# Order of the last two projection blocks in the two mixers of a hybrid decoder trunk: values' second half fifth, last heads' queries and keys sixth

## The chip, the cores and the metric

The kernel runs on one core of one Trainium2 chip. The metric is the device time of one execution in microseconds (us), lower is better. "Before" is the median of three runs. Beside it there is one profiled execution, with a trace of every engine: TensorE (PE), VectorE (DVE), ScalarE (ACT), GpSimd (POOL), and SyncE (SP), which issues the weight transfers.

## The reference

Two decoder layers over 256 tokens of width 1024. What the change touches is the token mixer of each layer:

```
proj = h @ w_in
q, k, v = 16 heads of 64 columns each
o_a = forgetting_attention(heads 0..4)
o_b = moba_attention(heads 5..9)          (q, k rotated)
o_c = dilated_attention(heads 10..15)     (q, k rotated)
y  = concat(rmsnorm(o_a), rmsnorm(o_b), rmsnorm(o_c)) * mix_gain
x  = x + y @ w_out
```

With 256 tokens the second mixer is plain causal attention, and the third is one softmax whose exponentials are multiplied by how many of the three windows hold a key. Behind each mixer comes a feed-forward part: a dense SwiGLU of width 3584 in layer 0, the top 2 of 8 experts in layer 1.

## The kernel before, in words

Everything is fp32, and the large products are made of three fp32r products: each weight tile in `raw` is cut into a high part (`cut_hi`, ACT, line 326) and a low part (`cut_lo`, DVE, line 331), and PE adds high by high, high by low and low by high (lines 1080 to 1082). Seven half tiles of cut weights are kept ahead of PE, and six raw tiles ahead of those.

Both mixers run the same code, `mixer(layer)`, written once per engine. The input projection has 24 half products, numbered by a step s from 0 to 23. Four steps make one block of `BLOCKS` (line 83): 512 output columns for both token tiles, in PSUM banks 0 and 1. A block ("qk", b) holds queries and keys of heads 4b to 4b+3, a block ("v", b) the values of heads 8b to 8b+7. At the last step of a block ACT scales and copies the first token tile (line 536) and DVE the second (line 850).

Blocks ("qk", 1) to ("qk", 3) are then rotated: the second token tile on POOL, and the first on DVE at the start of the next step (`rotate`, lines 352 to 357, six small operations).

Between the half products PE does the steps of the attention that the table `STEPS` (line 91) puts behind step s. For four heads b, `turn` transposes queries and keys (L1150), ACT and DVE copy them (L544, L857). Per head, `scores` are two products (L1163, L1164), `logits` add the mask and find the maximum on DVE (L786, L790), `exps` run on ACT (L517), and heads from 10 on are weighted on DVE (L799). `probs` transposes the probabilities (L1177), ACT copies them (L528), and `values` multiplies with v (L1193 to L1195). After every fourth head DVE divides by the row sums (`divide`, L809, L812). After head 11 it also sums the squares of the first two head groups (`sum_outputs`, L822), and at the very end those of the third.

Every engine walks the same steps in order, and does within a step what is its part. On DVE the order within a step is this (shortened):

```
for s in range(max(STEPS) + 1):
    for hh in steps(s, "probs"):
        if hh >= H_FOX + H_MOBA: weight(hh)
    if s % 4 == 0 and 0 < s <= PROJ_HALVES:
        ...  rotate(dve, link, b, 0, rope_by_dve)
    if s < PROJ_HALVES and s % 4 == 3:
        ...  dve.tensor_scalar(dst, src, rstd_x[:, 1:2], ...)
    for b in steps(s, "turn"): ...  dve.tensor_copy(qkT...)
    for hh in steps(s, "scores"): logits(hh)
    for hh in steps(s, "values"):
        if hh % 4 == 3: divide(hh // 4)
        if hh == NH - HB - 1: sum_outputs(0); sum_outputs(1)
    if s < PROJ_HALVES: cut_lo(dve, 2 * n0 + s + CUT_SLOTS)
```

PE does the half product of step s first, and then the attention steps in the order of the table. `turn(b)` waits for both rotations of block b. Steps from 24 on have no half product. When all heads are done, DVE normalizes (L661 to L670, L877), PE transposes the result (L1066), and the output projection begins with line 1080.

Of the kernel before, what the change touches and what calls it, by code (L numbers as in the profile page):

```python
# [79 lines left out]

BLOCKS = (("qk", 0), ("v", 0), ("qk", 1), ("qk", 2), ("qk", 3), ("v", 1))
PROJ_HALVES = 4 * len(BLOCKS)
HB = 4

# [8 lines left out]
         16: [("scores", 6), ("probs", 5), ("values", 4)], 17: [("scores", 7), ("probs", 6), ("values", 5)],  # L95
         18: [("turn", 2), ("probs", 7), ("values", 6)], 19: [("scores", 8), ("scores", 9), ("values", 7)],
         20: [("probs", 8), ("probs", 9), ("scores", 10), ("scores", 11)],
         21: [("turn", 3), ("probs", 10), ("probs", 11)], 22: [("scores", 12), ("scores", 13)],
         23: [("probs", 12), ("probs", 13), ("scores", 14), ("scores", 15)],
         24: [("values", 8), ("values", 9), ("probs", 14), ("probs", 15), ("values", 10), ("values", 11)],  # L100
         25: [("values", 12), ("values", 13), ("values", 14), ("values", 15)]}


def steps(s, kind):
# [26 lines left out]
def hybrid_trunk(nc, a, out):  # L131
    ctx = ExitStack()
    with ctx:
# [174 lines left out]
        def raw_half(m):  # L308
# [3 lines left out]

        split_tiles = [n0 + 2 * beta + half for n0 in MIX0 for beta, (kind, _) in enumerate(BLOCKS) if kind == "qk"
                       for half in range(2)]
# [19 lines left out]
        def block_out(beta, t):  # L334

            kind, b = BLOCKS[beta]
            if kind == "v":
# [28 lines left out]
        def _(sp):  # L366
# [35 lines left out]
            for layer in range(2):  # L402
                n = MIX0[layer]
                for kind, b in BLOCKS:
                    for half in range(2):
# [36 lines left out]
        def _(pool):  # L442
# [5 lines left out]
            for i, name in enumerate(order):  # L448
# [3 lines left out]
                if i in (1, 4):  # L452

                    if i == 1:
                        pool.wait_ge(const_in, 16)
                    for beta, (kind, b) in enumerate(BLOCKS):
                        if kind == "qk" and b:
# [195 lines left out]
        def _(dve):  # L653
# [59 lines left out]
            def mixer(layer):  # L713
# [113 lines left out]
                for s in range(max(STEPS) + 1):  # L827
# [12 lines left out]
                    if s % 4 == 0 and 0 < s <= PROJ_HALVES:  # L840
                        kind, b = BLOCKS[s // 4 - 1]
                        if kind == "qk" and b:
# [576 lines left out]
```

## Time and profile before

| | us |
|---|---|
| median of three runs | 1648.9 (1647.69 to 1649.21) |
| the profiled execution, its own time | 1650.17 |
| its span, first to last instruction | 1648.4 |
| PE busy | 1567.4 (95% of the span) |
| DVE busy | 1254.6 (76%) |
| ACT busy | 1023.0 (62%) |
| POOL busy | 18.7 (1%) |

The profiled execution took 1.27 us more than the median. Its span leaves out 1.8 us around it. PE's busy time counts pipelined matmuls whose ends are modelled, so the starts of its instructions tell more than their durations. The first mixer's projection runs from 20.91 us of the span to 125.69 us, the second's ends at 537.54 us.

### The profile page before, as it was taken

Reading aid. Unit: us, or ns where it says so; the run is one execution under the profiler, and the core shown is the slowest. Engines: PE = TensorE matmul, PEld = TensorE weight load, DVE = VectorE, ACT = ScalarE, POOL = GpSimd, SP = SyncE. Lnnn points to the kernel's source line nnn. Section 1 sums busy time; section 2 is a strip of 40 time slices with the busy share of each in tenths; the row PEclk is TensorE's granted clock in tenths of the full one; section 3 lists DMA queues with packets and bytes.
Section 4 is the critical chain, followed back from the end, with each engine's and each line's share of the span. In section 5 each row is a group of like instructions: output and inputs, shape, how many; then the busy total and the mean of one; then the engine's idle time right before and its main releaser. Section 6 shows DMA issues by size and latency. Waiting matters only on the chain.

```text
span 1648.4 us, 21128 instructions
## 1 busy us (share of the span) xinstructions
PE 1567.4 (95%) x7128; PEld 1198.7 (73%) x7128; DVE 1254.6 (76%) x1544; ACT 1023.0 (62%) x1230; POOL 18.7 (1%) x47
## 2 busy tenths in 40 slices
PE   5997999999899779999999999999999999999994
PEld 4776788887677657777777777777777777777772
DVE  5665754545566579989988988988998998998994
ACT  3453444444345347777777777777776777777782
POOL 0010000000001000000000000000000000000000
PEclk9997999999899779999999999999999999999997
DMA  9441555556333139999999999998998998998980
GB/s 323 142 128 64 190 180 179 184 191 184 102 119 127 64 114 334 359 348 338 366 336 339 364 349 328 361 372 307 363 365 307 369 362 307 370 365 306 369 317 29
DMA packets 197585, 437.75 MB, mean 266 GB/s; under 512 B 10132, under 2 KB 26516, under 8 KB 197396
## 3 DMA queue, kind: packets, MB, share of 16 engines
q1 hardware_dynamic: 196516, 433.31, 74.3%
q0 software_dynamic: 1008, 3.67, 0.6%
q8 instruction: 33, 0.54, 0.1%
q14 instruction: 28, 0.23, 0.0%
HBM read 435.91 MB, written 1.05 MB: 265 GB/s over the span
## 4 chain that ended last, share of the span: by engine, by line
PE 92%; DVE 5%; issue 1%; ACT 1%; SPq 1%; DMA 0%; DVEq 0%; ACTq 0%
PE bank L1080 28%; PE bank L1082 27%; PE bank L1081 27%; PE bank L1316 2%; PE bank L1326 2%; PE bank L1243 2%; DVE w_lo L331 1%; DVE hid L786 1%; PE bank L1177 1%; PE bank L1164 1%; PE bank L1163 1%; PE bank L1195 0%; PE bank L1194 0%; PE bank L1066 0%; DVE hid L799 0%
## 5 line engine op out<-in xcount | busy, mean ns | idle before, releaser
L331 DVE TENSOR_TENSOR w_lo<-raw,w_hi 128x1024 fp32r<-128x1024 f32 x820 | 989.7, 1224 | 235.2 <-ACT w_hi L326 218.5
L326 ACT CAST w_hi<-raw 128x1024 fp32r<-128x1024 f32 x820 | 856.0, 1051 | 417.2 <-PE bank L1082 412.9
L1080 PE MATMUL bank<-w_hi,hT_hi 128*112 128x512 f32 (+1 forms) x1376 | 562.0, 408 | 6.8 <-DVE hT_lo L710 3.4
L1082 PE MATMUL bank<-w_hi,hT_lo 128*112 128x512 f32 (+1 forms) x1376 | 545.6, 396 | 0.0
L1081 PE MATMUL bank<-w_lo,hT_hi 128*112 128x512 f32 (+1 forms) x1376 | 545.1, 396 | 0.0
L1080 PEld LDWEIGHTS bank<-w_hi,hT_hi 128*112 128x112 f32 (+1 forms) x1376 | 249.0, 181 | 94.1 <-issue 17.3
L1082 PEld LDWEIGHTS bank<-w_hi,hT_lo 128*112 128x112 f32 (+1 forms) x1376 | 248.7, 181 | 73.2
L1081 PEld LDWEIGHTS bank<-w_lo,hT_hi 128*112 128x112 f32 (+1 forms) x1376 | 249.4, 181 | 67.1 <-issue 2.0
L1080 PE MATMUL bank<-w_hi,hidT_hi 128*112 128x512 f32 (+1 forms) x560 | 221.6, 396 | 4.1 <-DVE hidT_lo L916 4.1
L1082 PE MATMUL bank<-w_hi,hidT_lo 128*112 128x512 f32 (+1 forms) x560 | 221.5, 396 | 0.0
L1081 PE MATMUL bank<-w_lo,hidT_hi 128*112 128x512 f32 (+1 forms) x560 | 220.9, 394 | 0.0
L1080 PEld LDWEIGHTS bank<-w_hi,hidT_hi 128*112 128x112 f32 (+1 forms) x560 | 99.4, 177 | 35.1 <-DVE hidT_lo L916 4.5
L1081 PEld LDWEIGHTS bank<-w_lo,hidT_hi 128*112 128x112 f32 (+1 forms) x560 | 99.4, 178 | 30.8
L1082 PEld LDWEIGHTS bank<-w_hi,hidT_lo 128*112 128x112 f32 (+1 forms) x560 | 99.3, 177 | 30.7
L1066 PE MATMUL bank<-const,h_tok 128*128 128x128 f32 x96 | 18.5, 363 | 33.8 <-DVE h_tok L680 21.9
L916 DVE TENSOR_TENSOR hidT_lo<-bank,hidT_hi 128x448 fp32r<-128x448 f32 (+1 forms) x70 | 43.6, 631 | 2.7 <-ACT hidT_hi L572 2.7
L565 ACT ACTIVATE hid<-bank 112x512 f32<-112x512 f32 x56 | 33.6, 600 | 18.1 <-PE bank L1082 18.1
L1066 PEld LDWEIGHTS bank<-const,h_tok 128*128 128x128 f32 x96 | 15.6, 190 | 36.2 <-issue 15.3
L470 ACT CAST hT_hi<-bank 128x512 fp32r<-128x512 f32 x24 | 12.5, 595 | 46.0 <-PE bank L1066 46.0
L1243 PEld LDWEIGHTS bank<-const,hid 112*128 112x128 f32 (+1 forms) x280 | 33.1, 140 | 9.1
L572 ACT CAST hidT_hi<-bank 128x448 fp32r<-128x448 f32 (+1 forms) x70 | 36.9, 537 | 3.4 <-PE bank L1243 3.4
L908 DVE TENSOR_TENSOR hid<-hid,bank 112x512 f32<-112x512 f32 x56 | 38.1, 681 | 0.0
(167 smaller groups left out, 718.7 us busy)
## 6 DMA issues: line engine op xcount, KB each, us to landing
raw<-in_l_we SPq DMA_DIRECT2D x336, 1024.0 KB, 5.1
raw<-in_l_w SPq DMA_DIRECT2D x42, 1024.0 KB, 5.1
raw<-in_l_w_in SPq DMA_DIRECT2D x32, 512.0 KB, 6.9
raw<-in_l_w_in SPq DMA_DIRECT2D x8, 1024.0 KB, 5.4
raw<-in_l_w_out SPq DMA_DIRECT2D x8, 1024.0 KB, 5.1
const<-in_const SPq DMA_DIRECT2D x1, 1168.5 KB, 9.0
x_res<-in_x SPq DMA_DIRECT2D x1, 1024.0 KB, 5.0
gain<-in_l_norm_mix POOLq DMA_DIRECT2D x2, 512.0 KB, 6.6
```

The costliest lines, as they stand in the source:

```text
L326: act.copy(w_hi[:, m % CUT_SLOTS, :], raw_half(m)).then_inc(hi_done, 1)
L331: dve.tensor_tensor(w_lo[:, m % CUT_SLOTS, :], raw_half(m), w_hi[:, m % CUT_SLOTS, :].bitcast(F32), ALU.subtract).then_inc(cut_done, 1)
L565: act.activation(hid[0:rows, t, :], bank[t][0:rows, :], ACT.Silu, scale=scale).then_inc(silu_done, 1)
L572: act.copy(hidT_hi[:, t, 0:cols], bank[2 + t][:, 0:cols]).then_inc(hidT_hi_done, 1)
L908: dve.tensor_tensor(hid[0:CAP, t, :], hid[0:CAP, t, :], bank[2 + t][0:CAP, :], ALU.mult).then_inc(hid_done, 1)
L916: dve.tensor_tensor(hidT_lo[:, t, 0:cols], bank[2 + t][:, 0:cols], hidT_hi[:, t, 0:cols].bitcast(F32), ALU.subtract).then_inc(hidT_done, 1)
L1066: ins = pe.transpose(turned(stage, k // 2)[:, c0:c0 + P], h[:, t, k * P:(k + 1) * P], ident)
L1080: pe.matmul(out, a_hi, hi, start=first, stop=False)
L1081: pe.matmul(out, a_hi, lo, start=False, stop=False)
L1082: return pe.matmul(out, a_lo, hi, start=False, stop=last)
L1243: ins = pe.transpose(bank[2 + t][:, c * width:(c + 1) * width], hid[0:width, t, c * P:(c + 1) * P], ident[0:width, 0:width])
L1316: ins = pe.matmul(bank[4 + half][:, k * CAP:(k + 1) * CAP], h[:, t, kk * P:(kk + 1) * P], rows, start=(t == 0), stop=(t == TT - 1))
```

## The change

The last two blocks of the projection change places, and the attention steps from step 21 on are placed anew. `turn(3)` moves from step 21 to step 24. The values of heads 8 to 11 move from step 24 to steps 21 to 23. The scores and probabilities of heads 12 to 15 move behind the last half product, and two steps, 26 and 27, are added. All of it holds for both mixers.

```diff
-BLOCKS = (("qk", 0), ("v", 0), ("qk", 1), ("qk", 2), ("qk", 3), ("v", 1))
+BLOCKS = (("qk", 0), ("v", 0), ("qk", 1), ("qk", 2), ("v", 1), ("qk", 3))
...
-         21: [("turn", 3), ("probs", 10), ("probs", 11)], 22: [("scores", 12), ("scores", 13)],
-         23: [("probs", 12), ("probs", 13), ("scores", 14), ("scores", 15)],
-         24: [("values", 8), ("values", 9), ("probs", 14), ("probs", 15), ("values", 10), ("values", 11)],
-         25: [("values", 12), ("values", 13), ("values", 14), ("values", 15)]}
+         21: [("probs", 10), ("probs", 11), ("values", 8)], 22: [("values", 9), ("values", 10)],
+         23: [("values", 11)], 24: [("turn", 3), ("scores", 12), ("scores", 13)],
+         25: [("probs", 12), ("scores", 14), ("probs", 13), ("scores", 15)],
+         26: [("values", 12), ("values", 13), ("probs", 14), ("probs", 15)],
+         27: [("values", 14), ("values", 15)]}
```

One line is added above the code, so each line number grows by one in the changed kernel.

Before, DVE comes to the rotation of the last block in the middle of the projection: behind the division for heads 4 to 7 (L809, L812) and one cut of weights (L331), and ahead of the logits of head 10 (L786).

```order
L809 RECIPROCAL small<-small 128x2x4
L812 TENSOR_TENSOR work<-bank,small 128x256 x2
L331 TENSOR_TENSOR w_lo<-raw,w_hi 128x1024
L352 TENSOR_TENSOR h_tok<-work,const 128x64
L353 TENSOR_TENSOR h_tok<-work,const 128x64
L354 TENSOR_TENSOR work<-work,const 128x2x4x8
L355 TENSOR_TENSOR work<-work,const 128x2x4x8
L356 TENSOR_TENSOR work<-work,h_tok 128x2x4x8
L357 TENSOR_TENSOR work<-work,h_tok 128x2x4x8
L786 ISA hid,small<-bank,const 128x128
```

In the changed kernel DVE comes to it behind the last half product, with the copy of the last block (L851), the division for heads 8 to 11 (L810, L813), the sums of squares (four of L823) and a cut (L332) ahead of it.

```order
L851 TENSOR_SCALAR work<-bank,small 128x2x256
L810 RECIPROCAL small<-small 128x2x4
L813 TENSOR_TENSOR work<-bank,small 128x256 x2
L823 ISA hid,small<-work 128x320
...
L332 TENSOR_TENSOR w_lo<-raw,w_hi 128x1024
L353 TENSOR_TENSOR h_tok<-work,const 128x64
L354 TENSOR_TENSOR h_tok<-work,const 128x64
L355 TENSOR_TENSOR work<-work,const 128x2x4x8
L356 TENSOR_TENSOR work<-work,const 128x2x4x8
L357 TENSOR_TENSOR work<-work,h_tok 128x2x4x8
L358 TENSOR_TENSOR work<-work,h_tok 128x2x4x8
L858 COPY work<-bank 128x512
```

What moved: the rotation now stands behind four pieces of DVE work that, before, came after it, and the copy of the turned keys (L858) follows it directly.

On PE, this is what followed the last half product before: the probabilities of heads 12 and 13, the scores of heads 14 and 15, values from head 8 on (L1193 to L1195, eight heads in all, of which some rows are left out), with the probabilities of heads 14 and 15 among them, and the transposes of the result (L1066).

```order
L1177 MATMUL bank<-const,hid 128x128 x6
L1163 MATMUL bank<-work 128x128
L1164 MATMUL bank<-work 128x256
...
L1193 MATMUL bank<-work,h_tok 128x64
L1194 MATMUL bank<-work,h_tok 128x64
L1195 MATMUL bank<-work,h_tok 128x64
...
L1177 MATMUL bank<-const,hid 128x128 x6
...
L1195 MATMUL bank<-work,probsT 128x64
L1066 MATMUL bank<-const,h_tok 128x128 x16
```

And this follows it in the changed kernel, from the values of head 11 on: the turn of the last block, the scores of heads 12 and 13, and then probabilities and scores in turns.

```order
L1196 MATMUL bank<-work,h_tok 128x64
L1151 MATMUL bank<-const,work 128x128 x8
L1164 MATMUL bank<-work 128x128
L1165 MATMUL bank<-work 128x256
...
L1178 MATMUL bank<-const,hid 128x128 x3
L1164 MATMUL bank<-work 128x128
L1165 MATMUL bank<-work 128x256
L1178 MATMUL bank<-const,hid 128x128 x3
...
L1178 MATMUL bank<-const,hid 128x128 x6
...
L1067 MATMUL bank<-const,h_tok 128x128 x16
```

What moved: the whole of the last block's attention, from its transposes on, stands behind the last half product, and the values of heads 8 to 11 stand ahead of it. The number of each operation is the same as before.

## Rows read from the trace of the kernel before

**Rows 1.** The page's chain that ended last: shares of the span by engine

```profile
PE 92%; DVE 5%; issue 1%; ACT 1%; SPq 1%; DMA 0%; DVEq 0%; ACTq 0%
```

**Rows 2.** PE's timeline, first mixer: start, us, engine line op, count, [idle before <- releaser]

```profile
61.51 0.48 PE L1163 MATMUL bank<-work 64*128 64x128 f32 x2
...
62.36 0.50 PE L1080 MATMUL bank<-w_hi,hT_hi 128*128 128x512 f32 x1
...
116.30 1.03 PE L1150 MATMUL bank<-const,work 128*128 128x128 f32 x8
...
121.75 0.50 PE L1163 MATMUL bank<-work 64*128 64x128 f32 x4
...
122.61 0.50 PE L1080 MATMUL bank<-w_hi,hT_hi 128*128 128x512 f32 x1
...
125.29 0.40 PE L1082 MATMUL bank<-w_hi,hT_lo 128*128 128x512 f32 x1
126.46 1.23 PE L1177 MATMUL bank<-const,hid 128*128 128x128 f32 x6 [0.77 <-DVE small L799]
...
132.32 1.59 PE L1177 MATMUL bank<-const,hid 128*128 128x128 f32 x6 [2.29 <-DVE small L799]
...
136.16 0.63 PE L1193 MATMUL bank<-work,h_tok 128*128 128x64 f32 x2
...
137.44 0.63 PE L1193 MATMUL bank<-work 128*128 128x64 f32 x2
...
140.85 0.63 PE L1195 MATMUL bank<-work,probsT 128*128 128x64 f32 x2
147.45 3.68 PE L1066 MATMUL bank<-const,h_tok 128*128 128x128 f32 x16 [5.97 <-DVE h_tok L877]
```

**Rows 3.** Windows in the first tail: us, busy PE PEld DVE ACT POOL, PEclk, DMA, GB/s

```profile
130.00:132.00 2.00, 0.03 (x1) 0.00 (x0) 1.93 (x7) 1.48 (x7) 0.00 (x0) 1.00 0.11 40
134.00:136.00 2.00, 2.00 (x12) 2.00 (x11) 0.00 (x0) 0.42 (x1) 0.00 (x0) 0.50 0.00 0
153.00:155.00 2.00, 2.00 (x9) 1.60 (x9) 0.00 (x0) 0.00 (x0) 0.00 (x0) 0.93 0.00 0
```

**Rows 4.** PE's timeline, second mixer: last half product, last values

```profile
537.14 0.40 PE L1082 MATMUL bank<-w_hi,hT_lo 128*128 128x512 f32 x1
...
551.85 0.64 PE L1195 MATMUL bank<-work,probsT 128*128 128x64 f32 x2
```

**Rows 5.** DVE's timeline, first mixer

```profile
112.61 0.22 DVE L352 TENSOR_TENSOR h_tok<-work,const 128x64 f32<-128x64 f32 x1
...
113.91 0.23 DVE L357 TENSOR_TENSOR work<-work,h_tok 128x64 f32<-128x64 f32 x1
...
118.34 0.68 DVE L857 COPY work<-bank 128x512 f32<-128x512 f32 x1
...
122.71 0.29 DVE L786 CUSTOM_DVE_ANT_0 hid<-bank,const 128x128 f32<-128x128 f32 x1 [2.56 <-PE bank L1164]
...
125.64 0.28 DVE L799 CUSTOM_DVE_ANT_0 hid<-hid,const 128x128 f32<-128x128 f32 x1
...
127.00 0.75 DVE L850 TENSOR_SCALAR work<-bank,small 128x512 f32<-128x512 f32 x1
...
130.37 1.22 DVE L331 TENSOR_TENSOR w_lo<-raw,w_hi 128x1024 fp32r<-128x1024 f32 x1
...
136.40 0.20 DVE L809 RECIPROCAL small<-small 128x8 f32<-128x8 f32 x1 [3.45 <-PE bank L1195]
...
139.74 0.08 DVE L822 DVE_READ_ACCUMULATOR2_ANT small<- 128x1 f32 x1
```

**Rows 6.** ACT's timeline, first mixer: exponentials of heads 12 and 13

```profile
123.72 0.40 ACT L517 ACTIVATE hid<-hid,small 128x128 f32<-128x128 f32 x1 [0.75 <-DVE small L790]
...
124.64 0.40 ACT L517 ACTIVATE hid<-hid,small 128x128 f32<-128x128 f32 x1
```

**Rows 7.** POOL's timeline, first mixer: last operation of the last block's rotation

```profile
110.26 0.32 POOL L357 TENSOR_TENSOR work<-work,rope_t 128x64 f32<-128x64 f32 x1
```

## The prediction

> **What bounds the kernel now.** I read the chain that ended last first: 92% of it is PE [rows 1]. A microsecond that PE stands idle in a mixer is not caught up later, since what follows hangs on PE too. So I went to the stretch where PE does not run back to back: the tail of a mixer, from the end of the last half product to the transposes of the result. PE's timeline gives its length. In the first mixer the last product ends at 125.29 + 0.40 = 125.69 and the last values end at 140.85 + 0.63 = 141.48, so 15.8 us [rows 2]. In the second it is 537.54 to 552.49, so 14.9 us [rows 4]; together 30.7 us. Behind the values come 5.97 us of DVE's normalization [rows 2], the same work before and after the change; I leave it out on both sides.
>
> The windows add the clock: 1.00 (2.4 GHz) at 130 to 132 us, 0.50 (1.2 GHz) at 134 to 136, and 0.93 again at 153 to 155 [rows 3]. It fell around a pause of 2.29 us on PE [rows 2] and stayed low through the values, one head of which takes 137.44 - 136.16 = 1.28 us there [rows 2]; at the upper level I take half, 0.64.
>
> **What costs nothing.** Both blocks have the same products, and the transfers of the two last blocks change places in SP's queue. Their cover is the half products and the tiles held ahead. In the tail DMA is busy only 0.11 of the time [rows 3], so the queue is not the limit; without that cover PE would wait for a tile. POOL's part of the rotation starts with DVE's copy of the block; its six operations, about 0.39 us apart up to 110.58 [rows 7], take some 2.4 us and end under DVE's work below. If that cover went, they would be the wait.
>
> **Ahead of the last product.** Values of heads 8 to 11 come in, 4 x 0.64 = 2.56 us. The turn (1.03) and the scores of a pair of heads (122.61 - 121.75 = 0.86) go out [rows 2]. So the last product ends 0.7 us later.
>
> **From there to the turn.** Before, the turn stood in the middle of the projection, with its rotation done long ahead. Now it waits for DVE, and the order shows what DVE does first: the copy of the last block 0.75; the division and the sums of squares, as they ran from 136.40 to 139.82, 3.42; a cut 1.22; and the rotation itself, 112.61 to 114.14, 1.53 [rows 5]. With 0.1 for handing over that is 7.0 us. The values of head 11 fill 0.64 of it, so PE stands still for 6.4 us. Nothing else is in its queue that it could do: all that is left hangs on this turn.
>
> **From the turn to the last values.** This chain was hidden under half products and now lies bare. I price it at the lower clock, since a pause of 6.4 us comes before it, and the clock fell around one of 2.29 us [rows 2, 3]. No row shows scores at 1.2 GHz. They lie between the 0.86 us of the upper level and twice that, 1.72; products are paced by the clock and hand-overs are not, so I take 1.45, nearer to the upper end. A single head takes as long as a pair (62.36 - 61.51 = 0.85) [rows 2], so splitting heads 14 and 15 apart costs a whole scores time more. In order:
>
> - turn, 8 transposes at the rate of 16 in 3.68 [rows 2]: 1.84; copy of the keys 0.68 [rows 5]; scores of 12 and 13: 1.45
> - logits of head 12, 122.71 to the exponentials at 123.72: 1.01 [rows 5, 6]; exponentials, 124.64 - 123.72: 0.92 [rows 6]; weighting, 125.64 to PE's start at 126.46: 0.82 [rows 2, 5]
> - probabilities of 12, three transposes: 0.69; scores of 14: 1.45; probabilities of 13: 0.69; scores of 15: 1.45
> - values of 12 and 13: 2.56; probabilities of 14 and 15: 1.38; values of 14 and 15: 2.56
>
> That is 17.5 us, and with three hand-overs of 0.1 it is 17.8. Head 15's logits, exponentials and weighting (1.01 + 0.92 + 0.82) run beside the values of 12 and 13 and the probabilities of 14 (2.56 + 0.69), so PE itself is the limit at the end.
>
> **The sum.** One mixer now takes 0.7 + 7.0 + 17.8 = 25.5 us, two take 51.0, against 30.7 before: +20.3 us. The profiled execution's own time was 1650.17, 1.27 us above the median; I put the difference on the median: 1648.9 + 20.3 = 1669.2. If the clock came back before the last two heads' values in one tail, that would return 2 x 0.64 = 1.3 us. I take half of it off and say **1668**.
>
> TensorE has a rule that speaks against this change: in the Trainium skill, "TensorE: Matmul & The Clock Gate", section "Why this matters for your kernels", a pause of the engine in the middle of a kernel sends its clock back to the lower of two levels. The trace agrees in its two levels and in the fall (1.00 to 0.50). By that page the sum is 1669; were it otherwise here, it would be the first rival's.
>
> **The rivals.** *The clock stays up.* For it: before the change PE still ran the first microseconds of its tail at 1.00 [rows 3]. Against it: the new pause is almost three times as long as the one around which the clock fell. The chain is then 1.03 + 0.68 + 0.86 + 1.01 + 0.92 + 0.82 + 0.39 + 0.86 + 0.39 + 0.86 = 7.82 to the scores of head 15, then that head's logits, exponentials, weighting and probabilities 3.14, a copy of at most 0.68, values 0.64 and 0.3 of hand-overs: 12.6. Two tails of 0.7 + 7.0 + 12.6 make 40.6, +9.9: 1658.8.
>
> *Faster: the turn starts early, and the tail runs at full clock to its end.* If DVE rotated right behind its copy, the turn would start 0.75 + 1.53 + 0.1 = 2.4 us after the last product, and PE would pause only 1.8 us, a shorter pause than the one around which the clock fell now. The point that decides is whether the rotation waits for division, sums and cut. Two tails of 0.7 + 2.4 + 12.6 make 31.4, +0.7. The 16 transposes of the result would then take 2 x 1.03 instead of 3.68, and the first 2.0 us of the output projection, which run at half rate until the windows show the clock back (153.3), would take half: 2.6 per mixer, 5.2 in all. So -4.5: 1644.4. For it: the values of heads 8 to 11 leave the low-clock stretch. Against it: the order on DVE. By the Trainium skill, the same page, the table under its title, VectorE's queue is strictly first in, first out; so by that row the rotation can't overtake, and this rival would have no chance at all. In the trace above, no row of DVE starts ahead of its place either.
>
> *No change.* The same early turn, but the clock has fallen when the result is transposed, as now: +0.7, 1649.6.
>
> That the change doesn't do what it says I give no chance: the order shows the turn behind the last half product.
>
> **The chances.** Low clock in the bare chain 0.83; clock up 0.10; early turn and full clock 0.03; early turn without that 0.04. About 0.2%, 3.3 us, is what a measurement of this kernel can tell from no change; so faster 0.03, same 0.04, slower 0.93. The range: with scores at 1.72 three times per mixer, the forecast grows by 1.6 us to 1671; at the other end I take in the rival with the clock up, 1658.8 less a microsecond or two for the 0.7 and the hand-overs. So 1657 to 1672.
>
> **What would show it.** In the trace of the changed kernel: the last product 0.7 us later; a pause of some 6 us on PE ahead of the turn, ended by DVE's rotation (L358); division, sums and cut between the copy and the rotation on DVE; the granted clock at 0.50 from the turn to the output projection; some 25 us from the last product to the last values in both mixers; and nothing moved elsewhere. I am wrong if the turn starts within 3 us of the last product, if the clock is at 1.00 in the chain, or if the feed-forward part behind the mixer gets shorter by what the tail lost.

## The result, and the profile after

The changed kernel takes 1670.49 us (median of 4 runs, 1668.94 to 1672.77), the kernel before 1648.3 us (4 runs of the same call, 1646.72 to 1649.21). The ratio is 1.0137, with a 95% interval of 1.0119 to 1.0154: slower by 22.2 us. The profiled execution has an own time of 1668.94 us and a span of 1667.2.

The chain that ended last, by engine, as the page gives it; it answers to [rows 1]:

```profile
PE 93%; DVE 4%; issue 1%; ACT 1%; SPq 1%; DMA 0%; DVEq 0%; ACTq 0%
```

PE is still what bounds the kernel. Next its timeline at the end of the first mixer, from the last half product to the output projection (start, us, engine line op, count, [idle before <- releaser]), against [rows 2]:

```profile
126.20 0.40 PE L1083 MATMUL bank<-w_hi,hT_lo 128*128 128x512 f32 x1
126.43 0.33 PE L1194 MATMUL bank<-work,h_tok 128*128 128x64 f32 x2
...
133.62 1.94 PE L1151 MATMUL bank<-const,work 128*128 128x128 f32 x8 [6.41 <-DVE work L358]
136.39 0.81 PE L1164 MATMUL bank<-work 64*128 64x128 f32 x4 [0.83 <-issue]
...
140.89 0.90 PE L1178 MATMUL bank<-const,hid 128*128 128x128 f32 x3 [2.85 <-DVE small L800]
141.72 0.79 PE L1164 MATMUL bank<-work 64*128 64x128 f32 x2
...
143.30 0.90 PE L1178 MATMUL bank<-const,hid 128*128 128x128 f32 x3
144.13 0.79 PE L1164 MATMUL bank<-work 64*128 64x128 f32 x2
...
145.71 0.69 PE L1194 MATMUL bank<-work,h_tok 128*128 128x64 f32 x2
...
148.32 1.49 PE L1178 MATMUL bank<-const,hid 128*128 128x128 f32 x6
...
151.93 0.63 PE L1196 MATMUL bank<-work,probsT 128*128 128x64 f32 x2
158.47 3.68 PE L1067 MATMUL bank<-const,h_tok 128*128 128x128 f32 x16 [5.90 <-DVE h_tok L878]
```

The last product ends at 126.60, the turn starts 7.02 us later, and the last values end at 152.56. So the tail is 25.96 us, where it was 15.8 [rows 2]. The second mixer repeats it to the hundredth: its last product ends at 546.13, its last values at 572.09, and the turn waits as long:

```profile
553.15 1.94 PE L1151 MATMUL bank<-const,work 128*128 128x128 f32 x8 [6.41 <-DVE work L358]
...
571.46 0.63 PE L1196 MATMUL bank<-work,probsT 128*128 128x64 f32 x2
```

The two tails grew by 10.2 and 11.0 us over [rows 2, 4]; with 0.4 per mixer ahead of the last product that is 22.0 us, against 22.2 by the medians. From the last values to the first output product it takes 9.70 us where it took 9.77, from there to the second mixer's first product 281.05 us where it took 280.91, and from the first expert product to the end 1038.6 us in both: nothing that hangs on the tails is given back later. The spans of the two profiled executions differ by only 18.8 us all the same. Most of the rest is the second mixer's projection: 102.82 us at a mean granted clock of 0.98 here, 105.38 us at 0.95 before. With the same blocks it took 105.4 to 105.8 us at 0.95 in the profiled executions of e1, e5 and e10 below, so I don't put this down to the change.

What the turn waited for stands on DVE, in this order (its timeline, first mixer):

```profile
126.64 0.75 DVE L851 TENSOR_SCALAR work<-bank,small 128x512 f32<-128x512 f32 x1 [1.79 <-PE bank L1083]
127.30 0.19 DVE L810 RECIPROCAL small<-small 128x8 f32<-128x8 f32 x1
...
130.63 0.08 DVE L823 DVE_READ_ACCUMULATOR2_ANT small<- 128x1 f32 x1
130.75 1.23 DVE L332 TENSOR_TENSOR w_lo<-raw,w_hi 128x1024 fp32r<-128x1024 f32 x1
131.89 0.22 DVE L353 TENSOR_TENSOR h_tok<-work,const 128x64 f32<-128x64 f32 x1
...
133.18 0.23 DVE L358 TENSOR_TENSOR work<-work,h_tok 128x64 f32<-128x64 f32 x1
```

Copy, division and sums of squares, cut, rotation: each is where the order put it, and PE's turn follows the last one by 0.2 us. Last the windows (us, busy PE PEld DVE ACT POOL, PEclk, DMA, GB/s), against [rows 3]:

```profile
128.00:130.00 2.00, 0.00 (x0) 0.00 (x0) 1.73 (x6) 0.26 (x1) 1.69 (x5) 1.00 0.64 249
132.00:134.00 2.00, 0.38 (x2) 0.41 (x3) 1.23 (x6) 0.00 (x0) 0.00 (x0) 0.50 0.00 0
150.00:152.00 2.00, 2.00 (x11) 2.00 (x11) 0.00 (x0) 0.33 (x1) 0.00 (x0) 0.50 0.03 8
164.00:166.00 2.00, 2.00 (x9) 1.53 (x9) 0.00 (x0) 0.00 (x0) 0.00 (x0) 0.85 0.00 0
```

The clock fell in the pause ahead of the turn and stayed at 0.50 (1.2 GHz) for the whole chain, though PE ran without a gap from 140.89 to 152.56. It came back only in the output projection.

### The profile page after: what moved, and what is told of

The parts are those of the page before. It is cut to its first block, busy times and chain, and to the rows that moved or that the text cites. A ratio compares the mean times of both kernels' runs of the same rounds, so it can differ in the third digit from the quotient of the medians.

```text
span 1667.2 us, 21135 instructions
## 1 busy us (share of the span) xinstructions
PE 1572.6 (94%) x7128; PEld 1202.5 (72%) x7128; DVE 1255.9 (75%) x1544; ACT 1023.6 (61%) x1230; POOL 19.9 (1%) x47
## 4 chain that ended last, share of the span: by engine, by line
PE 93%; DVE 4%; issue 1%; ACT 1%; SPq 1%; DMA 0%; DVEq 0%; ACTq 0%
PE bank L1081 28%; PE bank L1083 27%; PE bank L1082 27%; PE bank L1327 2%; PE bank L1317 2%; PE bank L1244 2%; PE bank L1178 1%; PE bank L1165 1%; PE bank L1164 1%; DVE w_lo L332 1%; PE bank L1151 1%; PE bank L1194 1%; PE bank L1067 1%; PE bank L1196 1%; PE bank L1195 0%
## 5 line engine op out<-in xcount | busy, mean ns | idle before, releaser
L332 DVE TENSOR_TENSOR w_lo<-raw,w_hi 128x1024 fp32r<-128x1024 f32 x820 | 989.9, 1223 | 242.3 <-ACT w_hi L327 225.1
L518 ACT ACTIVATE hid<-hid,small 128x128 f32<-128x128 f32 x64 | 28.7, 449 | 19.4 <-DVE small L791 19.2
```

The source lines that it names most:

```text
L332: dve.tensor_tensor(w_lo[:, m % CUT_SLOTS, :], raw_half(m), w_hi[:, m % CUT_SLOTS, :].bitcast(F32), ALU.subtract).then_inc(cut_done, 1)
```

## The experiments

Each edit stands in both mixers unless the text says otherwise, and each kernel ran several times beside the kernel before on the same chip (1648.1 to 1649.1 us there). "us" is the median of the runs. "Tail" is the time from the last half product's end to the last values' end in the profiled execution, first and second mixer. Fill products multiply tiles that lie in SBUF into a PSUM bank that nobody reads then; they add work and leave none out.

| run | us | ratio to before, 95% | tail, us |
|---|---|---|---|
| before | 1648.3 | | 15.8, 14.9 |
| changed | 1670.5 | 1.0119 to 1.0154 | 26.0, 26.0 |
| e3, first mixer only | 1660.7 | 1.0059 to 1.0084 | 26.0, 15.0 |
| e1, rotation first | 1662.0 | 1.0064 to 1.0094 | 22.2, 21.7 |
| e4, both pauses filled | 1660.1 | 1.0061 to 1.0085 | 20.2, 20.2 |
| e10, first pause filled | 1669.4 | 1.0105 to 1.0136 | 24.2, 24.2 |
| e11, second pause filled | 1661.7 | 1.0064 to 1.0090 | 22.0, 21.9 |
| e5, scores as a pair | 1667.8 | 1.0097 to 1.0132 | 24.9, 24.9 |
| e2, old blocks, late turn | 1662.3 | 1.0071 to 1.0097 | 23.6, 23.6 |
| e9, e2 with fill | 1653.3 | 1.0014 to 1.0034 | 17.5, 17.5 |
| e7, e1 + e5 + fill | 1653.2 | 1.0017 to 1.0036 | 17.5, 17.5 |
| e6, before with fill | 1641.1 | 0.9937 to 0.9966 | 11.8, 11.8 |
| e12, before, values earlier | 1643.7 | 0.9956 to 0.9980 | 10.5, 12.7 |
| e8, e12 with fill | 1636.5 | 0.9911 to 0.9938 | 10.5, 10.5 |

**Does each mixer pay half? (e3)** The tables of blocks and steps are picked by layer: the new ones in the first mixer, the old ones in the second.

```diff
-BLOCKS = (("qk", 0), ("v", 0), ("qk", 1), ("qk", 2), ("qk", 3), ("v", 1))
+OLD_BLOCKS = (("qk", 0), ("v", 0), ("qk", 1), ("qk", 2), ("qk", 3), ("v", 1))
+BLOCKS = (("qk", 0), ("v", 0), ("qk", 1), ("qk", 2), ("v", 1), ("qk", 3))
+BLOCKS_OF = (BLOCKS, OLD_BLOCKS)
```

> The change in the first mixer alone; the second mixer stands as before. Theory (each tail is paid by itself and nothing later gives it back): half of the 22 us, so about 1659 us. Rival (what one tail loses is made up in the part behind it, where weights could be further ahead): 1648 to 1652 us, or, if the first one is free and the second costs all, 1648.

It took 11.9 us more than before, about half of the loss.

**The wait for the rotation (e1).** DVE rotates right behind its copy of the last block; the division follows, and the sums and the cut run in later gaps of DVE. The edit, shortened and without the waits that go with it:

```diff
 dve.tensor_scalar(dst, src, rstd_x[:, 1:2], ...)
+if s == 23: rotate(dve, link, 3, 0, rope_by_dve)
...
-sum_outputs(0); sum_outputs(1)       # behind divide(2)
+sum_outputs(0)                       # s == 24, behind the copy of the keys
+sum_outputs(1)                       # s == 25
+cut_lo(dve, 2 * n0 + 23 + CUT_SLOTS) # s == 26
```

> The changed kernel, with DVE rotating the last block right behind its copy; the division follows the rotation, the sums of squares of the first group come behind the copy of the keys, those of the second behind the weighting of head 13, and the cut at step 26. Theory (the wait for the rotation is a cost by itself): the turn starts about 2.5 us after the last product instead of 7.0, so 4.5 us less per mixer, 9 in all: about 1661 us if the clock stays at 1.2 GHz in the chain, and down to about 1650 if the shorter pause keeps it at 2.4 GHz. Rival (the chain laid bare is the cost, and what DVE puts off comes back in it): within 2 us of the changed kernel's 1670.

It took 8.5 us off the changed kernel. The turn came 3.4 us behind the last product, not the 2.5 that DVE alone would give, since now POOL's half of the rotation ended last. PE's, DVE's and POOL's timelines of this run:

```profile
129.77 1.73 PE L1157 MATMUL bank<-const,work 128*128 128x128 f32 x8 [2.77 <-POOL work L358]
```

```profile
127.14 0.23 DVE L353 TENSOR_TENSOR h_tok<-work,const 128x64 f32<-128x64 f32 x1
...
128.84 0.36 DVE L358 TENSOR_TENSOR work<-work,h_tok 128x64 f32<-128x64 f32 x1
```

```profile
129.20 0.32 POOL L358 TENSOR_TENSOR work<-work,rope_t 128x64 f32<-128x64 f32 x1
```

From the turn to the last values it still took 18.8 us in the first mixer, at a clock of 0.50: the shorter pause didn't save the clock.

**The clock in the chain (e4, e10, e11).** Fill products stand in PE's two long pauses: 24 ahead of the turn and 9 behind the scores of 12 and 13 (e4), the 24 alone (e10), and 6 at the second place alone (e11).

```diff
-24: [("turn", 3), ("scores", 12), ("scores", 13)],
+24: [("fill", 24), ("turn", 3), ("scores", 12), ("scores", 13), ("fill", 9)],   # e4
```

> The changed kernel, with products of 512 columns that nobody reads: 24 in PE's pause ahead of the last block's turn and 9 between the scores of heads 12 and 13 and the probabilities of head 12. No work of the reference is left out. Theory (the chain is long since it runs at 1.2 GHz): the granted clock stays at 1.00 through the chain, which takes about 13 us instead of 18.9, so 5 to 6 us less per mixer: 1658 to 1661 us. Rival (hand-overs between engines make the length, not the clock): within 2 us of 1670.

> The changed kernel with fill products (24) ahead of the turn alone, in the pause of 6.4 us, and none in the chain behind it. Theory A, the pause ahead of the turn is what brings the clock down: the chain stays at 1.00 as in the run with both fills, 1660 (1658.5 to 1662). Theory B, the chain's own pauses bring it down too, the first of them about 2.8 us ahead of the probabilities of head 12: the clock falls behind it and up to 4 us per mixer come back, 1664 to 1668.

> The other half of the pair: the changed kernel with fill products (6) behind the scores of 12 and 13 alone, none in the pause of 6.4 us ahead of the turn. With both fills the clock stayed at 1.00 (1660.1); with the first alone it fell at the second pause (1669.4). Theory: either pause alone brings the clock down, so here it falls ahead of the turn and the chain runs at 0.50 as in the changed kernel: 1670 (1668 to 1672). Rival: PE at work without a gap behind the turn brings the clock back within the chain: 1661 to 1666.

e4 took 10.4 us off: the clock stayed at 1.00, and the chain ran from 132.90 to 146.20, 13.3 us. Its fill and its turn in PE's timeline:

```profile
126.97 5.73 PE L1201 MATMUL bank<-hT_hi 128*128 128x512 f32 x24 [0.32 <-DVE work L851]
132.90 1.09 PE L1151 MATMUL bank<-const,work 128*128 128x128 f32 x8 [0.20 <-DVE work L358]
```

With the pause of 6.4 us filled and the next one left (e10), nearly all of that is lost again: 1669.4. The clock fell around the second pause, as PE's timeline and the windows of e10 show:

```profile
139.90 0.90 PE L1178 MATMUL bank<-const,hid 128*128 128x128 f32 x3 [2.84 <-DVE small L800]
```

```profile
136.00:138.00 2.00, 0.93 (x8) 0.56 (x8) 0.90 (x7) 0.00 (x0) 0.00 (x0) 1.00 0.00 0
138.00:140.00 2.00, 0.10 (x1) 0.10 (x2) 1.61 (x10) 1.91 (x8) 0.00 (x0) 0.83 0.00 0
140.00:142.00 2.00, 2.00 (x7) 1.33 (x7) 0.73 (x4) 0.48 (x1) 0.00 (x0) 0.50 0.00 0
```

So theory B held in its mechanism, and its size was short of what came. By the tails (24.2 for 26.0) 3.5 us should remain of the gain, and the median shows 1.1; where the other 2.4 went the medians don't tell. In the two profiled executions the projections hide it: e10's took 106.37 and 105.81 us, the changed kernel's 105.66 and 102.82.

My theory for e11 fell. With the pause of 6.4 us left open, the clock fell in it as in the changed kernel, but six fill products behind the scores brought it back, and 8.8 us were saved. PE's timeline and the windows of e11:

```profile
133.30 1.94 PE L1151 MATMUL bank<-const,work 128*128 128x128 f32 x8 [6.40 <-DVE work L358]
...
137.66 2.93 PE L1201 MATMUL bank<-hT_hi 128*128 128x512 f32 x6
140.57 0.70 PE L1178 MATMUL bank<-const,hid 128*128 128x128 f32 x3
```

```profile
138.00:140.00 2.00, 2.00 (x6) 1.47 (x5) 1.73 (x12) 1.28 (x6) 0.00 (x0) 0.50 0.00 0
140.00:142.00 2.00, 2.00 (x9) 0.98 (x7) 1.21 (x8) 1.11 (x5) 0.00 (x0) 0.77 0.00 0
142.00:144.00 2.00, 2.00 (x14) 1.46 (x13) 1.39 (x8) 1.32 (x5) 0.00 (x0) 1.00 0.00 0
```

So either pause alone brings the clock down. The long one does it in e11, where the turn takes 1.94 us as in the changed kernel, against 1.09 in e4; but that lasts only until the fill, and e11 lies 1.6 us above e4. The larger part of the price hangs on the second place: behind a pause of 2.85 us there the rest of the chain ran at 0.50 (the changed kernel, e10), behind fill products at 1.00 (e4, e11), whatever stood in the long pause that I had blamed.

**The scores of 14 and 15 as a pair (e5).**

```diff
-25: [("probs", 12), ("scores", 14), ("probs", 13), ("scores", 15)],
+25: [("probs", 12), ("probs", 13), ("scores", 14), ("scores", 15)],
```

> The changed kernel with step 25 as probabilities of 12 and 13, then scores of 14 and 15. Theory (two heads' scores run side by side in the time of one, so splitting them apart costs one scores time at 1.2 GHz, 1.58 us, of which head 15's chain on DVE and ACT gives some back): 1.1 us less per mixer, about 1668 us. Rival (the chain through DVE and ACT of head 15 is what ends last): within 0.5 us of the changed kernel, 1670.

It took 2.7 us off; in the trace the chain is 17.85 us instead of 18.94. A scores time of 1.58 is saved, and about 0.5 comes back at the probabilities of 14 and 15, which start some 0.3 us late and take 1.83 us where they took 1.49.

**The bare chain without a wait for the rotation (e2, e9).** The blocks are in their old order, so the last block is rotated long ahead; only its turn and what hangs on it stand behind the last half product. e9 adds fill in its pauses: 6 products behind the turn, 5 behind the values of 9, 8 ahead of the probabilities of 14.

```diff
 BLOCKS = (("qk", 0), ("v", 0), ("qk", 1), ("qk", 2), ("qk", 3), ("v", 1))
-21: [("turn", 3), ("probs", 10), ("probs", 11)], 22: [("scores", 12), ("scores", 13)],
...
+21: [("probs", 10), ("probs", 11)],
+24: [("turn", 3), ("scores", 12), ("scores", 13), ("values", 8), ("values", 9)],
+25: [("probs", 12), ("scores", 14), ("probs", 13), ("scores", 15)],
+26: [("probs", 14), ("probs", 15), ("values", 10), ("values", 11)],
+27: [("values", 12), ("values", 13), ("values", 14), ("values", 15)]}
```

> The kernel before, block order untouched, with the turn of the last block, the scores and the probabilities of heads 12 to 15 behind the last product as in the changed kernel, and values from head 8 on behind and between them. Theory (most of the loss is the wait for the rotation and the low clock that it brings): the rotation is long done, the turn starts 1 us after the last product, which itself comes 1.9 us earlier, and the tail takes 17 to 20 us: 1648 to 1655 us. Rival (a bare chain alone costs what the change cost): 1662 us or more.

> The kernel before's blocks with the turn of the last heads behind the last half product (the earlier run of this order took 1662.3 and fell out of my theory), now with fill products in its three pauses: 6 behind the turn, 5 behind the values of 9, 8 ahead of the probabilities of 14. No rotation is waited for here, so what is tested is the bare chain alone. Theory: it cost so much because its own pauses brought the clock down; at 1.00 the tail is some 16 us instead of 23.6, so 1647 (1644 to 1652), no slower than the kernel before. Rival: it is the length of the chain of hand-overs, whatever the clock: 1657 or more.

Here my theory fell: e2 costs 13.5 us without any wait for a rotation. PE's timeline and the windows of e2 show why. The turn starts 0.9 us behind the last product, but the clock falls behind the chain's own pauses of 0.89 and 1.67 us, and from the values of head 8 on the chain runs at half rate:

```profile
124.51 1.06 PE L1151 MATMUL bank<-const,work 128*128 128x128 f32 x8 [0.89 <-ACT work L537]
127.24 0.50 PE L1164 MATMUL bank<-work 64*128 64x128 f32 x4 [1.67 <-issue]
...
137.63 0.90 PE L1178 MATMUL bank<-const,hid 128*128 128x128 f32 x3 [1.73 <-DVE small L800]
```

```profile
126.00:128.00 2.00, 0.76 (x8) 0.56 (x8) 1.14 (x2) 0.00 (x0) 0.00 (x0) 1.00 0.91 354
128.00:130.00 2.00, 2.00 (x13) 1.90 (x11) 1.69 (x10) 0.83 (x4) 0.00 (x0) 0.62 0.00 0
130.00:132.00 2.00, 1.61 (x7) 1.09 (x7) 1.52 (x9) 1.13 (x7) 0.00 (x0) 0.50 0.00 0
```

With fill in these pauses (e9) the clock stays at 1.00 up to the last values, and 9.0 us go. 4.2 us over its own runs of before remain, at a clock of 1.00. That is more than the theory allowed (1652) and less than its rival asked for (1657).

**All three together (e7).**

```diff
+24: [("fill", 11), ("turn", 3), ("scores", 12), ("scores", 13), ("fill", 9)],
+25: [("probs", 12), ("probs", 13), ("scores", 14), ("scores", 15)],
+26: [("values", 12), ("values", 13), ("fill", 5), ("probs", 14), ("probs", 15)],
+27: [("values", 14), ("values", 15), ("fill", 22)]}     # and DVE as in e1
```

> The changed kernel with all three costs taken off together, in both mixers: DVE rotates right behind its copy, heads 14 and 15 run their scores as a pair, and fill products (their result is not read) stand in PE's pauses: 11 ahead of the turn, 9 behind the scores of 12 and 13, 5 behind the values of 13, 22 behind the values of 15. Theory: the wait for the rotation, the low clock in the bare chain and the unpaired scores are all that the change costs. Against the run with fill products alone (1660.1) the turn comes 3.6 us earlier per mixer (-7.2), the pair gives some 0.4 per mixer at full clock (-0.8), and the transposes of the result at full clock give 2 to 3 per mixer (-5): 1647, between 1644 and 1651, turn some 3.4 us behind the last product, chain about 13 us, granted clock 1.00 up to the output projection. Rival: the late turn itself, with its bare chain of hand-overs, still costs even at full clock and with the early rotation: 1654 or more.

1653.2 lies between the theory and its rival. The wait to the turn was 3.55 us as expected, but the chain took 13.96 us, more than the 13.30 of e4. By its trace the pair costs time at full clock: the scores of 14 now stand behind the probabilities of 13, and PE waits ahead of the probabilities of 13, 14 and 15. No run has the pair alone at full clock, and e7 also moves DVE's sums into the chain, so this reading is not shown by an edit of its own.

```profile
135.43 0.55 PE L1184 MATMUL bank<-const,hid 128*128 128x128 f32 x3 [0.67 <-DVE small L800]
136.35 0.55 PE L1184 MATMUL bank<-const,hid 128*128 128x128 f32 x3 [0.37 <-DVE small L800]
...
140.73 0.55 PE L1184 MATMUL bank<-const,hid 128*128 128x128 f32 x3 [0.27 <-DVE small L800]
141.65 0.55 PE L1184 MATMUL bank<-const,hid 128*128 128x128 f32 x3 [0.38 <-DVE small L800]
```

So behind the probabilities of 12 PE sets the chain's pace at 1.2 GHz, where it ran without a gap, and the hand-overs through DVE and ACT set it at 2.4 GHz.

**Does the old order gain too? (e6, e12, e8)** Its tail runs at half rate as well [rows 3]. e6 fills its pauses. e12 moves the values of 10 and 11 ahead of the probabilities of 14, so that DVE can divide earlier, without fill; the first sum of squares then waits for head 14's transposes, since it writes where they read. e8 is e12 with fill.

```diff
-24: [("values", 8), ("values", 9), ("probs", 14), ...
-25: [("values", 12), ("values", 13), ("values", 14), ("values", 15)]}
+24: [("values", 8), ("values", 9), ("fill", 8), ("probs", 14), ...          # e6
+25: [("values", 12), ("values", 13), ("values", 14), ("values", 15), ("fill", 22)]}
```

```diff
-24: [("values", 8), ("values", 9), ("probs", 14), ("probs", 15), ("values", 10), ("values", 11)],
-25: [("values", 12), ("values", 13), ("values", 14), ("values", 15)]}
+24: [("values", 8), ("values", 9), ("values", 10), ("values", 11), ("fill", 4), ("probs", 14), ("probs", 15)],
+25: [("values", 12), ("values", 13), ("values", 14), ("values", 15), ("fill", 24)]}   # e8; e12 without fill
...
+dve.wait_ge(probs_tr_done, NH * layer + 15)
 sum_outputs(0)
```

> The kernel before, with products of 512 columns that nobody reads: 8 in PE's pause ahead of the probabilities of heads 14 and 15, 22 in the pause ahead of the transposes of the result. No work of the reference is left out. Theory (the clock falls in the pauses, and the tail pays for it): values of six heads at full rate, 3.8 us less; transposes of the result 1.6 us less; start of the output projection 1 us less; per mixer 5 to 6.4, so 1636 to 1639 us. Rival (the values' own work lets the clock fall anyway, or the fillers only get in the way): 1646 us or more.

> The kernel before with the values of heads 10 and 11 ahead of the probabilities of 14 and 15 (as in the run of 1636.5), but without fill products. Theory: what the fill brought hangs on the clock, and the order alone brings at most the start of DVE's division; without fill PE still pauses ahead of the probabilities of 14, now with two heads' values (1.28 at full clock) in place of one and a smaller pause of about 1.0 us. If the clock falls as before: 1646 to 1649. Rival: the pause of 2.29 us shrinks so far that the clock stays up to the last values: 1640 to 1644.

> The kernel before with fill products again, and the values of heads 10 and 11 ahead of the probabilities of 14 and 15, so that DVE divides heads 8 to 11 in the gap of 1.9 us in which it stood idle in the earlier run with fill (1641.1). A wait for the transposes of head 14's probabilities stands ahead of the first sum of squares, which overwrites them. Fill: 4 ahead of the probabilities of 14, 24 behind the values of 15. Theory: with the clock at 1.00 DVE sets the end of the tail, and its division for heads 12 to 15 starts right behind the last values, about 137.2 instead of 138.75: 1.5 us less per mixer, about 1638 (1636 to 1640). Rival: what ended last there was PE, not DVE: 1640 to 1643, no difference.

All three beat both kernels. e6 gained 7.6 us, less than I expected, because at full clock DVE ends last. Its timeline in e6 shows the division for heads 8 to 11 waiting, and the one for 12 to 15 starting late, 0.8 us behind the last values (137.94):

```profile
135.30 0.20 DVE L809 RECIPROCAL small<-small 128x8 f32<-128x8 f32 x1 [1.93 <-PE bank L1195]
...
138.75 0.20 DVE L809 RECIPROCAL small<-small 128x8 f32<-128x8 f32 x1
```

In e8 the first division starts at 133.07, and the second 0.14 us behind the last values (136.38):

```profile
133.07 0.20 DVE L809 RECIPROCAL small<-small 128x8 f32<-128x8 f32 x1
...
136.52 0.20 DVE L809 RECIPROCAL small<-small 128x8 f32<-128x8 f32 x1
```

e8's 1636.5 us are 12.6 under before, the best of the study. In e12, where nothing but the order (and the wait that it needs) changes, the runs lie between 1638.59 and 1644.96; their median, 1643.7, is 4.4 under before and in the range of the rival, not of my theory. In the profiled one (1639.58) the first tail stayed at 1.00 and the second fell to 0.50 behind the same pause of 0.95 us, which cost it 2.2 us. So my expectation that the clock would fall in both tails as before was wrong for that execution; what it did in the others no trace shows.

## Why the prediction came out as it did

The forecast was 1668.0 in a range of 1657 to 1672; it came to 1670.5. Its first mechanism, a bare chain at the lower clock behind a long wait for DVE, is what the trace shows. By its steps:

- **Ahead of the last product**, predicted +0.7. From the start of half product 21 to the end of the last one it took 12.69 us in both mixers, against 12.28 and 12.27: +0.4. The sum behind the 0.7 was wrong: the values of head 11 stand behind the last half product (126.43), not ahead of it as I wrote, there and in the section on the change, and I counted them a second time in the wait. Three heads' values, 1.9 us, are what the turn and the scores that went out took. Most of the 0.4 is a longer wait ahead of the probabilities of heads 10 and 11, 0.78 us where it was 0.46.
- **From there to the turn**, predicted 7.0 with a pause of 6.4. Measured 7.02 and 6.41. Each piece on DVE took what the rows of before gave.
- **From the turn to the last values**, predicted 17.8. This is the term that was mis-sized: 18.9 in both mixers. A head's scores took 1.58 (141.72 to 143.30) where I chose 1.45, too far from the upper end, 1.72. The values of two heads took 2.61 and 2.82, and each change between transposes and scores some 0.14 more than the durations that I had added up. In all a mixer cost 26.4 us where I had 25.5.
- **The late return of the clock**, for which I took off half of 1.3 us, did not happen: 0.50 until the output projection.
- **POOL's rotation** was priced at nothing under DVE's work, and as the next wait if that cover went. Both were so: it ended at 130.35, ahead of DVE's 133.41, and in e1 the turn waited for it.
- **The transfers**, also priced at nothing: no wait of PE in the tails ends on a weight tile.

The step whose reason failed is the price of the chain "at the lower clock, since a pause of 6.4 us comes before it". The clock was low, and that pause is enough to bring it down, but it is not what kept it low. e10 fills it and is nearly as slow; e11 leaves it and has the clock back within the chain; e2 has no such pause and runs at half rate from the values of head 8 on. That the price held all the same is luck in part: the chain's own pauses, which I had not priced, do the same. By the Trainium skill, "TensorE: Matmul & The Clock Gate", section "Why this matters for your kernels", a long enough pause of the engine in the middle of a kernel sends its clock to the lower level. The runs agree that it falls around pauses (of 6.4, 2.84 and 1.67 us here), and show that it doesn't take the longest of them: with that one gone, the next one in the chain did the same.

The rivals named the right levers and gave too much for them. The early turn with the chain at full clock, "no change", was to end at 1649.6. e1 and e2 have the early turn, but their chains fell to 0.50 without fill: 1662.0 and 1662.3. e7 and e9 have both, with fill, and took 1653.2 and 1653.3. The clock that stays up was to give 1658.8: e4, which forces it, took 1660.1.

What the 22.2 us consist of, by the runs that remove one cost: the wait for the rotation 8.5 (e1), or 8.2 by the change against e2; the low clock 10.4 (e4), or 9.0 (e9 against e2). About 4 remain with both gone (e7, and e9). These pieces need not add up: e7 also pairs the scores and fills the pause behind the last values, and e2 and e9 have the values of heads 8 to 11 in their tails. The remaining 4 us are measured against a kernel whose own tail runs at half rate. Against the old order at the same full clock (e8), the late turn still costs 16.7 us in e7, 14.0 of it in tails of 17.5 against 10.5. In e7 3.55 us per mixer of that lie ahead of the turn, where DVE and POOL rotate; the rest are the hand-overs of four heads' attention, which half products used to hide and which lie bare at any clock.

## What to carry to other kernels

Before a block that starts a long chain of hand-overs is moved to the end of a stage, write down what will lie bare behind it, engine by engine; what was free under other work costs its full latency there, and the queue ahead of its first step on DVE besides. Price such a stretch at the clock that its own pauses leave it with, not at that of the work ahead. Where PE pauses in a tail anyway, filling the pause with products that nobody reads is a cheap test of what the clock costs, and here, in the old order, it was a gain of 7.6 us; moving two heads' values into such a pause gained 4.4 us without any fill.

## What the runs showed of the hardware

**Eleven microseconds of work without a gap left the clock low.** In the changed kernel PE ran transposes, scores and values from 140.89 to 152.56 without a pause and stayed at 0.50. In e11 it ran a turn, scores and six fill products (2.93 us) and rose to 1.00 right behind them.

**The same pause can end either way.** Behind one of 0.95 us the clock stayed up in one tail of e12 and fell in the other.

**DVE and POOL slow each other in small operations.** Alone, one step of DVE's rotation takes 0.22 to 0.23 us [rows 5], and one of POOL's 0.32 [rows 7]. In e1, where they ran side by side, DVE's last four took 0.35 to 0.36, and POOL's no longer than alone. In the changed kernel POOL ran beside DVE's sums of squares, which take both inputs from SBUF, and its last three took longer, 0.64, 0.47 and 0.46 (its timeline, without the last):

```profile
128.24 0.31 POOL L355 TENSOR_TENSOR work<-work,const 128x64 f32<-128x64 f32 x1
128.62 0.64 POOL L356 TENSOR_TENSOR work<-work,const 128x64 f32<-128x64 f32 x1
129.35 0.47 POOL L357 TENSOR_TENSOR work<-work,rope_t 128x64 f32<-128x64 f32 x1
```

By the Trainium skill, "SBUF — State Buffer", section "Who interferes with whom", a DVE instruction with two inputs in SBUF and a GpSimd instruction that reads SBUF hold each other up. DVE's last four steps in e1 and POOL's last three here agree; DVE's first two in e1 ran beside POOL at 0.23 and 0.24 us all the same.
